# Two units of the second group's projection moved ahead of the first group's chunk loop

## The diff under test

In the setup, TensorE projects one quarter of the second group's first x tile after each of the six remaining states' steps and after each of the two `products`: eight quarters, the tile's two halves. The chunk loop of the first group starts at quarter 8 and takes six quarters a chunk where it took seven, so that both orders meet at quarter 56. ScalarE writes the first of four `skip` tiles, the next weights' high part, the convolution weights and the first half's middle tap before `back(0, 0)`; VectorE convolves that half in the setup, before `mask_products(0, 0)`; GpSimd makes the low part of one weight tile before its last `decayed_inputs`. In the first group's loop, each of the first units is convolved one place earlier, and the first z half is kept in chunk 2 where it was chunk 3.

```diff
@@ GpSimd
                 wait(pool, "xu_free", 8)
+                split_lo(pool, 7, 1)
                 decayed_inputs(0, 7)
...
-                        if c in early:
+                        if c in early and (j, c) != (0, 0):
                             split_lo(pool, 10 * j + (XB + early[c]), early[c] % 2)
@@ TensorE
+                def ahead(q):
+
+                    if q % 4 == 0:
+                        wait(pe, "pp_free", UB - 1 + q // 4)
+                    project(q // 4, XB, 0, q // 4, q % 4)
+
                 for i in range(2, 8):
                     unstage(0, i)
                     state(0, i - 2)
+                    ahead(i - 2)
                 wait(pe, "xu_free", 8)
                 for b in range(2):
                     products(0, b)
+                    ahead(6 + b)
                 state(0, 6)
...
+                    per_step, done = (6, 8) if j == 0 else (QPS, 0)
...
-                        quarter(QPS * c)
-                        quarter(QPS * c + 1)
+                        q0 = done + per_step * c
+                        quarter(q0)
+                        quarter(q0 + 1)
                         if c < CH - 1:
                             state(j, 7 + c)
-                        quarter(QPS * c + 2)
-                        quarter(QPS * c + 3)
+                        quarter(q0 + 2)
+                        quarter(q0 + 3)
                         outputs(j, c)
-                        for q in range(4, QPS):
-                            quarter(QPS * c + q)
+                        for q in range(q0 + 4, q0 + per_step):
+                            quarter(q)
@@ ScalarE
+                split_hi(act, 7, 1)
+                skip(0, 0)
+                conv_weights(1)
+                wait(act, "y_set", 1)
+                centre(2 * XB, 2 * XB, 0, 0, pp[:, 0, :])
                 back(0, 0)
                 exponentials(0, 0)
-                for kt in range(4):
+                for kt in range(1, 4):
                     skip(0, kt)
...
                         if c == 3:
-                            tangent_z(0)
+                            tangent_z(int(j == 0))
...
-                            middle(UNIT_B[c])
+                            middle(int(j == 0))
...
-                            middle(UNIT_B[c])
+                            middle(UNIT_B[c] + (j == 0))
...
-                        if c == 3:
+                        if j == 0 and c == 2:
+                            tangent_z(0)
+                        elif j and c == 3:
                             tangent_z(1)
-                        if c > 1 and c in UNIT_B:
+                        elif c > 1 and c in UNIT_B:
                             middle(UNIT_B[c])
...
-                            middle(UNIT_C[c])
+                            middle(UNIT_C[c] + (j == 0 and c == 1))
@@ VectorE
                 update(0, 3)
+                wait(dve, "gconv_done", 2)
+                convolve(ch0, UB, 0, 0)
                 mask_products(0, 0)
...
-                            keep_z(0)
+                            keep_z(int(j == 0))
...
-                            convolve(ch, UB * j + UB, 0, 0)
+                            convolve(ch, UB * j + (UB + (j == 0)), 0, int(j == 0))
...
-                            convolve(ch, UB * j + (UB + 1), 0, 1)
+                            u = UNIT_B[c] + (j == 0)
+                            convolve(ch, UB * j + (UB + u), u // 2, u % 2)
...
-                        if not last and c == 3:
+                        if j == 0 and c == 2:
+                            keep_z(0)
+                        elif not last and j and c == 3:
                             keep_z(1)
...
-                            u = UNIT_C[c]
+                            u = UNIT_C[c] + (j == 0 and c == 1)
```

More of the change, by code:

```diff
@@ L2927, in tangent_z @@
                                              scale=0.5).then_inc(S["z_tanh"], 1)
-                    conv_weights(j + 1)
+                    if j:
+                        conv_weights(j + 1)
                     for c in range(CH):
@@ L2933, in group @@
                         if c == 3:
-                            tangent_z(0)
-                        if c in SPLIT_EARLY:
+                            tangent_z(int(j == 0))
+                        if c in SPLIT_EARLY and (j, c) != (0, 0):
                             split(SPLIT_EARLY[c])
@@ L3260, in group @@
                 def group(j, last):
-                    ch = Chain(dve, S["v_step"], START["v_step"] + steps0 + STEPS * j)
+                    ch = Chain(dve, S["v_step"], START["v_step"] + steps0 + STEPS * j - (3 if j else 0))
                     def tile(f):
@@ L3289, in group @@
                         if not last and c == 1:
-                            convolve(ch, UB * j + (UB + 1), 0, 1)
+                            u = UNIT_B[c] + (j == 0)
+                            convolve(ch, UB * j + (UB + u), u // 2, u % 2)
                         if c < CH - 1:
                             update(j, 7 + c)
-                        if not last and c == 3:
+                        if j == 0 and c == 2:
+                            keep_z(0)
+                        elif not last and j and c == 3:
                             keep_z(1)
-                        if not last and c > 1 and c in UNIT_B:
+                        elif not last and c > 1 and c in UNIT_B:
                             u = UNIT_B[c]
@@ L3371, in group @@
                     both(j + 1, 0)
-                    assert ch.n == STEPS, ch.n
+                    assert ch.n == STEPS - 3 * (j == 0), ch.n
                 def o_rest(k):
```

## The program it belongs to

```python
def _ssd_mixer(h, w_in, conv_w, conv_b, dt_bias, a_log, d_skip, norm_w, w_out):
    proj = h @ w_in
    z = proj[..., :SSM_INNER]
    xbc = proj[..., SSM_INNER:SSM_INNER + SSM_CONV_DIM]
    ...
    xbc = lax.conv_general_dilated(xbc, conv_w[:, None, :], (1,), [(2, 2)], ...)   # 5 taps, per channel
    xbc = jax.nn.silu(xbc + conv_b)
    xs, bm, cm = ...                            # x: 32 heads of 64; B, C: 4 groups of 128
    y_f = _ssd_scan(xs, dt_f, a[0], bm, cm)     # chunks of 128 positions, state carried over
    y_b = flip(_ssd_scan(flip(xs), flip(dt_b), a[1], flip(bm), flip(cm)))
    y = y_f + y_b + d_skip[:, None] * xs
    y = _rms_norm(y * jax.nn.silu(z), norm_w)
    return y @ w_out
```

## The kernel as it stood

| | before |
|---|---|
| median of 3 runs | 2025.94 us (2024.24 to 2027.69) |
| profiled execution | 2029.9 us |
| its span | 2028.1 us |
| TensorE busy | 1976.4 us (97%) |
| VectorE busy | 1333.6 us (66%) |
| ScalarE busy | 1061.2 us (52%) |
| GpSimd busy | 1266.6 us (62%) |
| TensorE's share of the chain that ended last | 81% |

### Profiler output for the unedited kernel

The page is one execution under the profiler, slowest core; times in us unless marked ns, Lnnn a source line. Parts: engine busy times, 40 slices in busy tenths (PEclk is TensorE's granted clock), DMA queues, the critical chain, the costliest instruction groups (busy, mean ns, idle before and its releaser), DMA issues.

```text
span 2028.1 us, 30439 instructions
## 1 busy us (share of the span) xinstructions
PE 1976.4 (97%) x10759; PEld 1573.3 (78%) x10759; DVE 1333.6 (66%) x2595; ACT 1061.2 (52%) x2578; POOL 1266.6 (62%) x841
## 2 busy tenths in 40 slices
PE   7999999999999999999998999899999999999998
PEld 4888887878887788777786867687787787777887
DVE  7547566475575664756646676798598598487553
ACT  5454555555555555445455255675575575585320
POOL 0566775867768667686684355376576576586572
PEclk8999999999999999999998999999999999999999
DMA  9111222222212222223225533555365355367431
GB/s 296 51 57 59 76 85 64 79 68 76 84 55 87 81 66 79 59 74 105 55 78 174 168 104 60 149 177 161 115 177 161 115 177 161 115 199 232 177 124 42
DMA packets 117590, 229.27 MB, mean 113 GB/s; under 512 B 22464, under 2 KB 55872, under 8 KB 117440
## 3 DMA queue, kind: packets, MB, share of 16 engines
q1 hardware_dynamic: 117440, 227.32, 37.1%
HBM read 199.42 MB, written 27.86 MB: 112 GB/s over the span
## 4 chain that ended last, share of the span: by engine, by line
PE 81%; DVE 8%; issue 3%; ACT 3%; POOL 3%; SPq 2%; DMA 1%; POOLq 0%; DVEq 0%; ACTq 0%
PE pp L683 27%; PE pp_s L2466 15%; PE po L683 10%; PE sp_ L746 4%; PE tp L756 4%; PE po L830 2%; DVE stage_s L3146 2%; PE pp_s L2670 2%; PE yo_p L2670 2%; PE po L819 2%; PE st_p L2483 1%; PE st_p L2670 1%; PE fill L2670 1%; DVE vv L3067 1%; PE yo_p L2498 1%
## 5 line engine op out<-in xcount | busy, mean ns | idle before, releaser
L683 PE MATMUL pp<-h_forms_hi,w_f 128*128 128x512 f32 x1576 | 516.5, 396 | 2.4 <-POOL w_f L572 2.4
L683 PEld LDWEIGHTS pp<-h_forms_hi,w_f 128*128 128x128 f32 x1576 | 296.3, 188 | 76.5 <-issue 8.2
L683 PE MATMUL pp<-h_forms_lo,w_f 128*128 128x512 f32 x788 | 307.6, 390 | 0.0
L572 POOL TENSOR_TENSOR w_f<-w_raw,w_f 128x512 fp32r<-128x512 f32 x154 | 199.1, 1312 | 154.4 <-ACT w_f L1026 154.4
L2466 PE MATMUL pp_s<-h_hi,w_hi_s 128*128 128x512 f32 x624 | 269.2, 431 | 5.2 <-DVE stage_s L3146 2.7
L1087 ACT ACTIVATE prob<-prob,mz 128x256 f32<-128x256 f32 (+2 forms) x384 | 169.9, 444 | 161.6 <-DVE mz L1334 161.4
L2466 PE MATMUL pp_s<-h_hi,w_lo_s 128*128 128x512 f32 x624 | 245.0, 393 | 0.0
L2466 PE MATMUL pp_s<-h_lo,w_hi_s 128*128 128x512 f32 x624 | 244.3, 391 | 0.0
L572 POOL TENSOR_TENSOR w_f<-w_f_raw,w_f 128x512 fp32r<-128x512 f32 x117 | 151.0, 1290 | 95.7 <-ACT w_f L1026 95.6
L683 PE MATMUL po<-h_forms_hi,w_f 128*128 128x512 f32 x632 | 209.3, 391 | 0.0
L683 PEld LDWEIGHTS pp<-h_forms_lo,w_f 128*128 128x128 f32 x788 | 148.4, 188 | 28.6
(11 more groups left out here) (568 smaller groups left out, 4417.4 us busy)
## 6 DMA issues: line engine op xcount, KB each, us to landing
w_raw<-in_a_w SPq DMA_DIRECT2D x80, 512.0 KB, 3.6
rw<-cum_rows SPq DMA_DIRECT2D x32, 1024.0 KB, 6.0
w_raw_s<-in_b_w SPq DMA_DIRECT2D x40, 512.0 KB, 4.6
ew<-exp_rows SPq DMA_DIRECT2D x64, 256.0 KB, 7.0
v<-in_ada_w SPq DMA_DIRECT2D x48, 256.0 KB, 3.0
qk<-merge_rows SPq DMA_DIRECT2D x42, 256.0 KB, 4.2
yT_b<-trunk SPq DMA_DIRECT2D x32, 256.0 KB, 2.6
stage_s<-yT_b SPq DMA_DIRECT2D x14, 512.0 KB, 4.6
```

Of the source, the lines that this page charges most:

```text
L572: return nc.gpsimd.tensor_tensor(out, x, hi.bitcast(F32), ALU.subtract)
L683: last = nc.tensor.matmul(bank, w[:, b], h[:, b], start=b == 0 and t == 0, stop=b == KS - 1 and t == 2)
```

## On the chip

Run time stayed within half a per cent, up by 0.43%.

The change makes the kernel slower. The medians are 2035.61 us (2031.88 to 2038.54, 7 runs) after it and 2028.08 us (2024.24 to 2030.01, 7 runs) before it on the same chips; the ratio is 1.0043, with a 95% interval of 1.003 to 1.0055. The forecast was 2022.5 us. The profiled execution of after took 2037.42 us, its span is 2035.6 us.

What follows compares the result with a forecast made beforehand. The prediction took TensorE to bound the kernel on both sides of the setup's end, but not in it. Filled gaps gain 6.5 us, new loop waits cost 3: 3.5 us gained, 2022.5 us, range 2018.8 to 2027.0.

Steps and rivals of the forecast that it cites:

- Gaps filled in the setup: Setup's end, TensorE: eight moved quarters, 11 us, fill 6.5 of 7.4 us idle and lengthen the setup by 4.5 us.
- Quarter 32: Opening chunk 4: TensorE waits about 3 us for unit 4, convolved some 6 us after chunk 3's outputs, with 2.7 us between.
- the step that failed: First group's loop: quarters run ahead of unmoved convolutions, costing about 3 us at quarter 32 and a little at others.
- a little: First group's loop: waiting expected at places other than quarter 32, given no size of its own.
- full clock throughout: Setup's end, 40 us from 1280: TensorE's idle 7.4 us were read as lying at full clock.
- The forecast's way to the other side: Convolution before `mask_products(0, 0)` delays chunk 0, loop runs at VectorE's pace, TensorE's new waits exceed 7 us: about 2029 us.
- Slower by over 0.2%: Whole kernel: the outcome of a time over 0.2% slower, given a chance of 0.10.
- The sum: Whole kernel: 6.5 us from filled gaps less 3 us of waiting, 3.5 us gained, 2022.5 us.

## Looking back

### Why the prediction was wrong

**The main cause.** The change lets TensorE start the first group's loop eight quarters ahead, but what those quarters need didn't move by as much: the weights of the third tile (for quarter 16) and the convolution of unit 4 (for quarter 32) kept their places in the chunks, and that of unit 2 (for quarter 16) moved up only inside chunk 1. TensorE executes in order, so it stands at the first quarter that isn't fed, with the states and outputs of the chunk behind it. It waits 7.1 us before quarter 16 and 4.8 us before quarter 32; before the change no wait in the setup's end or this loop was over 2.04 us. With TensorE's order left as it is and only the feeds of these two quarters moved forward, the kernel was level with the one before (ratio 1.0008, 0.9997 to 1.002, against 1.0043 for the change), and the stretch from the setup's first state to the first gate of the tail took 133.5 us rather than 144.6 (133.2 before the change).

**Gaps filled in the setup: right at the place, but for one wait.** The forecast was that eight quarters, 11 us of work, fill 6.5 of 7.4 us of gaps and so lengthen the setup by 4.5 us. TensorE is now busy 19.80 of 20 us from 1280 us, where it was 14.30. But from the first state to state 6 it takes 24.0 us where it took 16.7: 7.3 us more, and 3.1 of them are a wait before state 6, since VectorE convolves the moved half ahead of the mask and of the update that this state needs. With the mask put ahead of that convolution this wait went, and the part up to state 6 took 20.8 us; but waits of 1.3 and 2.6 us came behind it, and the whole stretch still took 144.2 us. VectorE had no gap of over 0.2 us there from 1303.85 until about 1325.7 us. With the loop's quarters put back into their old chunks, the stretch took 136.6 us, and waits of 3.1, 4.5 and 1.2 us stood around chunk 0, which had lost its quarters. So projections put into the setup's gaps left a hole where they came from, unless the later quarters moved up behind them, and those weren't fed in time. The loss lies behind the setup: from state 6 to the tail's first gate the forecast had 8 us less (11 us of work gone, 3 us of waiting added), and it was 4.2 us more (120.6 against 116.4). With both feeds moved it was 109.5, 6.9 us less.

**Quarter 32: the mechanism right, the size too small.** The forecast named quarter 32, unit 4 and the two quarters that TensorE has in between, and took 3 us. It is 4.8 us, and with the slow clock behind it 7.5 us: so much less the stretch took with this one unit convolved a chunk earlier. The forecast had unit 4 convolved some 6 us after the outputs of chunk 3; it was 7.7 us (1359.61 to 1367.35 us). VectorE was late: its eight multiply-adds for chunk 4 took 6.7 us rather than 2.2 (the last part takes this up), and ended 1.8 us after those outputs.

**Quarter 16: the step that failed.** For the waits before all other quarters than 32 the forecast allowed "a little". It was 7.1 us before quarter 16. Both feeds of this quarter were late: its tile's low part was ready at 1327.7 us and unit 2's bank at about 1326.2, while TensorE stood there from 1320.7. The forecast looked at the order of convolutions for quarter 32 only; that this tile's weights are split only in the middle of chunk 1 was never laid beside the quarter's new place, ahead of that chunk's outputs. With both of these feeds a chunk or a step earlier, the wait was 3.3 us and the stretch 3.7 us shorter.

**The clock: left out of the sum.** The forecast read "full clock throughout" and kept it. After waits of 3.1, 7.1 and 4.8 us matmuls start 0.43 us apart and not 0.23 for 7, 7 and 10 starts, at the lower level of 1.2 GHz rather than 2.4: about 24 x 0.20 = 4.8 us more. The waits before the change, of 2.04 us at most, had left the granted clock at 1.00. The Trainium skill, in "TensorE: Matmul & The Clock Gate", section "Wait — 56ns, not 53.3ns?", gives 426.7 ns from start to start for back-to-back matmuls of 512 columns at the lower level; the trace agrees with 0.43 us.

**The rivals.** The forecast's way to the other side, about 2029 us, had two parts. The first was that the moved convolution delays chunk 0: with the mask ahead of it the stretch took 144.2 us in place of 144.6. The second, that the loop runs at VectorE's pace, was also wrong, as VectorE fed the same order of TensorE in 133.5 us once its own was changed. What it foresaw as the outcome, new waits of over 7 us, came true for another reason than it gave: they were 11.9 us in the loop, with the clock on top. Slower by over 0.2% had a chance of 0.10. The sum was 3.5 us gained; in the stretch it is 11.4 us lost (waits 15.0 and clock 4.8, less the 7.9 of before), and 8.7 us by the ratio of the times.

**What stays open.** Even with both feeds moved the kernel was not under the one before: waits of 3.1 and 3.3 us were left, each with a lower clock behind it. The mask ahead of the moved convolution together with both feeds was not run. Whether an order exists that turns the setup's gaps into time wasn't tried.

### What to carry to other kernels

- When work on an in-order engine is moved ahead, write down for each piece everything it needs (weights loaded, split on both engines, the buffer it reuses), with the place of each in its own engine's program. Every feed has to move by as much as its reader; the first one that doesn't sets the end, and the engine's other work waits behind it.
- A wait for two things is put down to the later one. Before mending the one named, look up when the other was ready: with the weights of quarter 16 alone a chunk earlier, its wait went from 7.1 to 5.7 us.
- Several short gaps are cheaper than one long one of about the same sum, where the clock holds through the short ones: here six waits of 7.9 us in all, none over 2.04, left the clock at 1.00, and the one of 7.1 us was followed by seven starts at half the pace.

### What the runs showed of the hardware

VectorE's eight multiply-adds of 128x128 for a chunk take 2.19 us at the end of the setup, where GpSimd stands idle, and 6.73 us in chunk 3 of the changed kernel. These rows of its timeline show it beside GpSimd (the second row is GpSimd's first instruction behind the first, with 5.37 us idle ahead of it):

```profile
1308.20 2.19 DVE L3086 SCALAR_TENSOR_TENSOR vv<-cbm,fac,vv 128x128 f32<-128x128 f32 x8
...
1310.47 2.39 POOL L2363 TENSOR_TENSOR vv<-rw,vv 128x1024 f32<-128x1024 f32 x1 [5.37 <-DVE vv L3086]
...
1354.68 6.73 DVE L3086 SCALAR_TENSOR_TENSOR vv<-cbm,fac,vv 128x128 f32<-128x128 f32 x8
...
1355.12 2.44 POOL L2066 TENSOR_TENSOR w_lo_s<-w_raw_s,w_hi_s 128x1024 fp32r<-128x1024 f32 x1
...
1357.52 2.69 POOL L2373 TENSOR_TENSOR trunk<-trunk,us 128x512 f32<-128x512 f32 x2
```

Over the whole run the median of one is 343 ns and the longest 2475 ns, about the 2.44 us of one GpSimd instruction that runs at the same time. It looks as if one VectorE instruction were held for as long as a GpSimd instruction lasts; no run here isolated it. The Trainium skill, in "SBUF — State Buffer", section "Who interferes with whom", says that a VectorE instruction with two inputs in SBUF contends with a GpSimd instruction that reads SBUF, and that the later one is blocked for the whole instruction; both kinds are met here, and the trace agrees with its 2475 ns. If so, the held time counts as busy: these 6.73 us hold 2.19 us of work, and a high busy share of VectorE beside GpSimd work is partly such holding. The kernel before has the same at that place (6.43 us), so it is no cause of the difference, but by the rows part of why unit 4 comes late.
